# A second PSUM bank for transposes, taken from the seven of the matmul groups

## The chip, the cores and the metric

The kernel runs as one program on the 8 cores of one Trainium2 chip. Each core has its own TensorE (PE), VectorE (DVE), ScalarE (ACT), GpSimd (POOL), SyncE (SP, which here only issues DMAs) and 16 DMA engines. The cores do not exchange data; every core works on its own sequence. The time of an execution is that of the slowest core, in microseconds (us) on the device, and a kernel's time is the median of its runs.

## The reference, cut to what matters

One layer of a hybrid decoder, for one prompt of 2048 tokens and 16 short sample sequences of 4 tokens on each core, with a model width of 1024:

```python
h = rmsnorm(x, g_pre)
q, k, v, z_a, r, glu_in, z_b, g_a, g_b = split(h @ w_in)
# branch A: gated linear attention, 4 heads, dk = 128, dv = 256
log_a = log_sigmoid(r @ w_a_up + b_a_up) / 16
o, S  = gla_chunked(q, k, v, log_a, S0)          # recurrent state S per head
y_a   = (rmsnorm_head(o) * silu(z_a)) @ w_a_out
# branch B: causal depthwise convolution over 31 tokens
u     = glu_a * sigmoid(glu_g)
y_b   = (silu(layernorm(conv31(u))) * silu(z_b)) @ w_b_out
x = x + (sigmoid(g_a) * y_a + sigmoid(g_b) * y_b) @ w_o
x = x + sigmoid(x @ w_pg) * (p @ w_pe)
y = rmsnorm(x, g_final)                          # outputs: y, S and the last rows of u
```

## The kernel before, in words

The prompt is done in two halves of 1024 tokens (`hf` 0 and 1); the 64 sample tokens ride along in half 0 as columns 1024 to 1087. In half 0 a feature-major product is cut into three column blocks of 384, 352 and 352 tokens (`b` = 0, 1, 2), in half 1 into two of 512. Activations lie feature-major (`hT`, `za`, `cv`, `zb`, `mT`, `x1T`) or token-major (`vt`, `xt`).

Each engine has its own hand-written program; semaphores tie them together. An engine executes its list in order: a wait at the head holds everything behind it. The order of TensorE's work is: transposes of h and V (line 284), decays, K and Q, za, then a loop over 8 chunks `j` that I call the **glu loop**, the convolution (line 347) with the sample sequences (lines 358 and 363) between its channel groups, the gate `ga`, statistics, `ya`, `zb`, `gb` and `yb` (all line 275), then the **wo stage** (x1 = x + m @ w_o, token-major, line 284) and the **pg stage** (x1 @ w_pg on line 284 and p @ w_pe on line 576).

One iteration `j` of the glu loop, on TensorE, is: the attention product `att(j)` (line 443), the state products `dS(j)` (line 448, two banks), the gate groups `glu(j,0,b)` for all b (line 275), the transposes of the normalised output of chunk j-1 (`on_tr`, line 298), the output products `o(j)` (lines 467 and 468, two banks, kept until the next `on_tr`), then the value groups `glu(j,1,b)` for all b (line 275). Readers: ScalarE turns `glu(j,0,b)` into `sg` (line 683), copies the state (line 688), and, between the `sg` of b = 1 and of b = 2, squares o (line 694). Only two `sg` buffers exist, so the `sg` of b = 2 also waits until VectorE has used the one of b = 0. VectorE turns `att` into `attm` (line 877), `dS` into the state S (line 885), and multiplies `sg` with `glu(j,1,b)` into `ur` (line 899) and, after the last b, into `uf` (line 904), which is what releases the bank of the last value group.

Every matmul group writes one PSUM bank. Which one it gets is settled when the program is built, by a queue of free banks in the order of their release: the group takes the bank that has been in the queue longest, and TensorE first waits for the last reader of what stood there.

```python
    def take(self, pe, *group):
        i, freed = self.free.pop(0)
        if freed is not None:
            pe.wait_ge(*freed[0].ge(*freed[1:]))
        self.seen[group] = i
        return self.t[i]

    def give(self, group, sig, *event):
        self.free.append((self.seen[group], (sig,) + event))
```

Seven banks (`ps0` to `ps6`) are in that queue. The eighth, `pst`, is for transposes alone: 8 transposes of 128x128 fill it, one reader on ScalarE or VectorE copies it out, and `pt_take` makes each set of transposes wait for the reader of the set before. Transposes are those of h (`h_tr`, read on ScalarE line 596 in half 1), of the decayed keys (`kd_tr`), of the attention output (`on_tr`, read on VectorE line 863) and of x1 (`x1_tr`, read on VectorE line 1014).

In the wo stage of half 0, chunk j is: `wo(0,j)`, `wo(1,j)`, `x1_tr(j-2)`, and after j = 3, 5, 7 also `h_tr` of a chunk of half 1, whose input `hb` VectorE makes on line 791 from a row statistic of POOL. Two more, `h_tr(1,0)` and `h_tr(1,1)`, stand one behind the other just before the stage. In the pg stage, chunk j is four groups: `pg(0,j)`, `pe(0,j)`, `pg(1,j)`, `pe(1,j)`. ScalarE reads `pg` into `FT` (line 776), VectorE multiplies it with `pe` (line 1040), POOL adds it to x1 (line 1078), ScalarE squares (line 639), and VectorE scales the row (line 1030), after which it is stored. ScalarE also makes the statistic of the next half's rows there (line 592), for which a row of x must have been loaded.

Of the kernel before, what the change touches and what calls it, by code (L numbers as in the profile page):

```python
# [5 lines left out]
F32 = mybir.dt.float32  # L6
# [63 lines left out]
def build_program(known):  # L70
# [143 lines left out]
    ps = Banks([nc.alloc_psum_tensor(f"ps{i}", [128, 512], F32) for i in range(7)], known.get("banks"))  # L214
    PT = nc.alloc_psum_tensor("pst", [128, 8, 128], BF16)
# [52 lines left out]
    def pe_program(pe):  # L268
# [60 lines left out]
        def kd_tr(hf, hd):  # L329
            pe.wait_ge(*v_kdT.ge(hf, hd, len(BL[hf]) - 1))  # L330
            pt_take()
# [3 lines left out]
            pt_free.append((a_kdec, hf, hd))  # L335
# [35 lines left out]
        for hf in H:  # L371
# [44 lines left out]
            for c in range(8):  # L416
# [6 lines left out]
                if c == 1 and hf == 0:  # L423
                    pt_take()
# [3 lines left out]
                    pt_free.append((a_kdec, 0, "s"))  # L428

            def on_tr(j):  # L430
                pe.wait_ge(*a_on.ge(hf, j, 3))
                rows_tr(on[j % 2], 8, 128, g_on, (hf, j), v_og, hf, j)
                ps.give(("o", hf, j, 0), a_on, hf, j, 3)
                ps.give(("o", hf, j, 1), a_on, hf, j, 3)
# [63 lines left out]
            for c in range(8):  # L498
# [7 lines left out]
                if c == 6 and hf == 0:  # L506
                    pe.wait_ge(*a_on.ge(0, "s"))
                    rows_tr(on[0], 4, 128, g_on, (0, "s"), v_og, 0, "s")
# [76 lines left out]
    def act_program(act):  # L585
# [38 lines left out]
        def kd_copy(hf, hd):  # L624
# [3 lines left out]
            A(out=kdec[:, :, hd * 128:(hd + 1) * 128], in_=PT[:, :, :], func=AF.Copy).then_inc(*a_kdec.up(hf, hd))  # L628
# [14 lines left out]
        for hf in H:  # L643
# [23 lines left out]
            for c in range(8):  # L667
# [5 lines left out]
                if c == 1 and hf == 0:  # L673
                    act.wait_ge(*g_kdT.ge(0, "s"))
                    A(out=kdec_s[:].rearrange("p (h k) -> p h k", h=4), in_=PT[0:64, 0:4, :], func=AF.Copy).then_inc(*a_kdec.up(0, "s"))
# [108 lines left out]
    def dve_program(dve):  # L784
# [16 lines left out]
        for hf in H:  # L801
            nb, nch = len(BL[hf]), NCH[hf]
            if hf == 0:
                for j in range(nch):
                    dve.wait_ge(*g_h.ge(0, j))
                    dve.tensor_copy(out=hT[:, :, col(j)], in_=PT[:, :, 0:TS(j)]).then_inc(*v_hT.up(0, j))
# [51 lines left out]
            def og(j):  # L858
# [3 lines left out]
                for c in range(2):  # L862
                    ins = STT(out=za[:, c::2, col(j)], in0=PT[:, c::2, :], scalar=ggla[:, c:c + 1], in1=za[:, c::2, col(j)], op0=ALU.mult, op1=ALU.mult)
# [80 lines left out]
            if hf == 0:  # L944
# [321 lines left out]
    at["banks"] = ps.seen  # L1266
    return nc, at
# [85 lines left out]
```

## Time and profile before

| | |
|---|---|
| median of 3 runs | 1059.44 us (1053.88 to 1061.51) |
| profiled execution | 1060.18 us, span of the slowest core 1059.0 us |
| spans of the cores | 1049.8 to 1059.0 us |
| TensorE busy | 922.5 us, 87% of the span |
| VectorE, ScalarE, GpSimd busy | 452.9, 381.9, 143.5 us |
| mean granted TensorE clock | 0.951 (1.00 is 2.4 GHz, 0.50 is 1.2 GHz) |

TensorE works nearly all the time, but busy time is an average over stages that have different limits. What a wait costs has to be read in its own stage: in a timeline, a row gives the start, the time, the engine, the line, and in brackets how long that engine sat idle before it and what ended the idling. "pst" is the bank of the transposes, "ps" any of the others.

### The profile page before, as it was taken

What the parts mean: (1) busy time and instruction counts of PE and PEld (TensorE: products, weight loads), DVE (VectorE), ACT (ScalarE), POOL (GpSimd) and SP (SyncE); (2) the same over time, 40 slices, a digit from 0 to 9 for tenths busy, and PEclk for the clock granted to TensorE, in tenths of its full rate; (3) what the DMA queues carried; (4) which work ended last, traced back from release to release, by engine and by line L of the source; (5) the groups of instructions that cost most, each with busy time, mean ns of one, the idle gap of its engine ahead of it and who ended that gap; (6) DMA issues with size and microseconds to landing.
All of it is one profiled execution on the core that took longest, in us unless ns stands there. A gap on an engine that the chain in (4) does not pass through costs nothing.

```text
span 1059.0 us, 17667 instructions; the slowest of 8 cores (1049.8 to 1059.0 us)
## 1 busy us (share of the span) xinstructions
PE 922.5 (87%) x6229; PEld 496.3 (47%) x6229; DVE 452.9 (43%) x806; ACT 381.9 (36%) x757; POOL 143.5 (14%) x212
## 2 busy tenths in 40 slices
PE   1599999986668999999786899999995999999993
PEld 1246666653334666665342335545542444444541
DVE  3145605554425286246342424405552038244443
ACT  1253345551112355321334353346641344411242
POOL 2011001120112100010033510001110000000045
PEclk9899999996889999999897989999998999999997
DMA  9919654839997825346242254345869334454012
GB/s 188 176 53 159 135 106 90 177 62 210 238 214 247 205 46 138 62 87 146 79 80 80 100 110 80 72 87 126 168 90 199 103 63 80 80 96 106 19 45 116
DMA packets 44006, 124.83 MB, mean 118 GB/s; under 512 B 12863, under 2 KB 16080, under 8 KB 37648
## 3 DMA queue, kind: packets, MB, share of 16 engines
q0 software_dynamic: 9248, 53.36, 29.9%
q1 hardware_dynamic: 34672, 70.33, 24.6%
q8 instruction: 53, 0.87, 0.3%
q14 instruction: 33, 0.27, 0.1%
HBM read 153.71 MB, written 25.02 MB: 169 GB/s over the span
## 4 chain that ended last, share of the span: by engine, by line
PE 72%; DMA 11%; issue 5%; POOL 4%; SPq 3%; DVE 3%; ACT 1%; DVEq 0%; POOLq 0%; ACTq 0%
PE ps L275 47%; PE ps L284 12%; DMA xr<-x_p 4%; PE ps L347 3%; DMA reps<-e_d 3%; DMA rep<-u_d 2%; POOL xt L1078 2%; PE pst L298 2%; PE ps L324 2%; SPq L1164 2%; DMA vec<-vec 1%; POOL small L1062 1%; DMA S0f<-sgla 1%; DVE FT L1040 1%; SPq L1169 1%
## 5 line engine op out<-in xcount | busy, mean ns | idle before, releaser
L275 PE MATMUL ps<-hT,slab 128*128 128x512 bf16 (+2 forms) x2240 | 412.6, 343 | 2.8 <-ACT sg L683 2.1
L275 PEld LDWEIGHTS ps<-hT,slab 128*128 128x128 bf16 x2240 | 217.8, 98 | 180.5 <-issue 7.5
L347 PE MATMUL ps<-rep,wc 128*32 128x512 bf16 (+1 forms) x1024 | 75.6, 456 | 46.0 <-DMA reps<-e_d 26.5
L1052 POOL DMA_DIRECT2D slab<-wslab x48 | 28.7, 600 | 488.0 <-PE ps L275 438.9
L347 PEld LDWEIGHTS ps<-rep,wc 128*32 128x32 bf16 (+1 forms) x1024 | 35.0, 111 | 84.3 <-issue 70.2
L284 PE MATMUL ps<-slab,hT 128*128 128x512 bf16 (+1 forms) x272 | 71.3, 415 | 3.3 <-DMA slab<-wslab 3.3
L284 PE MATMUL ps<-slab,x1T 128*128 128x512 bf16 (+1 forms) x272 | 67.7, 394 | 1.7 <-DVE FT L1040 1.7
L284 PE MATMUL ps<-slab,mT 128*128 128x512 bf16 (+1 forms) x272 | 64.9, 397 | 1.9 <-DVE mT L1008 1.9
L710 ACT ACTIVATE cv<-ps,vec 128x512 bf16<-128x512 f32 (+1 forms) x40 | 23.6, 611 | 107.4 <-PE ps L347 107.4
L275 PE MATMUL ps<-zb,slab 128*128 128x512 bf16 (+2 forms) x320 | 57.8, 342 | 0.0
L275 PE MATMUL ps<-za,slab 128*128 128x512 bf16 (+2 forms) x320 | 57.4, 342 | 0.0
L1078 POOL TENSOR_TENSOR xt<-xt,FT 128x512 f32<-128x512 f32 (+1 forms) x34 | 42.4, 1266 | 86.3 <-DVE FT L1040 86.3
L936 DVE TENSOR_TENSOR sq<-cv 128x512 bf16<-128x512 bf16 (+1 forms) x40 | 16.0, 415 | 83.2 <-ACT cv L710 83.2
L1006 DVE SCALAR_TENSOR_TENSOR FT<-gT,ps 128x352 f32<-128x352 bf16 (+2 forms) x40 | 23.8, 594 | 58.9 <-PE ps L275 58.0
L298 PE MATMUL pst<-cstb,hb 128*128 128x128 bf16 (+1 forms) x136 | 12.7, 249 | 40.2 <-DVE hb L791 29.6
L284 PEld LDWEIGHTS ps<-slab,hT 128*128 128x128 bf16 (+1 forms) x272 | 26.6, 105 | 39.2 <-issue 17.2
L1060 POOL TENSOR_SCALAR small<-small 128x1 f32<-128x1 f32 (+3 forms) x51 | 12.8, 250 | 236.0 <-ACT hb L592 115.0
L634 ACT ACTIVATE x1b<-xt 128x1024 bf16<-128x1024 f32 (+1 forms) x17 | 18.0, 1056 | 72.1 <-DVE xt L1019 72.1
L755 ACT ACTIVATE gT<-ps 128x352 bf16<-128x352 f32 (+2 forms) x40 | 20.9, 522 | 62.8 <-PE ps L275 62.8
L275 PEld LDWEIGHTS ps<-zb,slab 128*128 128x128 bf16 x320 | 31.3, 98 | 25.8
L284 PEld LDWEIGHTS ps<-slab,mT 128*128 128x128 bf16 (+1 forms) x272 | 27.3, 103 | 34.3 <-issue 7.6
L275 PEld LDWEIGHTS ps<-za,slab 128*128 128x128 bf16 x320 | 31.3, 98 | 25.8
(134 smaller groups left out, 1134.1 us busy)
## 6 DMA issues: line engine op xcount, KB each, us to landing
slab<-wslab POOLq DMA_DIRECT2D x48, 1024.0 KB, 9.9
rep<-u_d SPq DMA_DIRECT2D x48, 257.8 KB, 8.4
xr<-x_p SPq DMA_DIRECT2D x16, 512.0 KB, 7.1
S0f<-sgla SPq DMA_DIRECT2D x16, 512.0 KB, 8.4
gss<-Sout SPq DMA_DIRECT2D x16, 512.0 KB, 4.8
xt<-x_p SPq DMA_DIRECT2D x16, 512.0 KB, 7.6
y_p<-xt SPq DMA_DIRECT2D x16, 512.0 KB, 2.6
rep<-u_d SPq DMA_DIRECT2D x16, 257.5 KB, 9.5
```

The source lines that it names most:

```text
L275: ins = pe.matmul(p[:, 0:n], lhsT=sl[:, k * 512 + off:k * 512 + off + 128], rhs=src[:, k, c0:c0 + n], start=(k == 0), stop=(k == 7))
L284: ins = pe.matmul(p[0:TS(j), 0:512], lhsT=src[:, k, col(j)], rhs=sl[:, k * 512:(k + 1) * 512], start=(k == 0), stop=(k == 7))
L298: ins = pe.transpose(out=PT[:, k, 0:rows], in_=src[0:rows, k * 128:(k + 1) * 128], identity=ident_b[0:rows, 0:rows])
L324: ins = pe.matmul(p[:, (j % 4) * 128:(j % 4) * 128 + TS(j)], lhsT=Lt[0:TS(j), j, hd * 128:(hd + 1) * 128], rhs=triC_s if j == 8 else triC, ...
L347: ins = pe.matmul(p[32 * i:32 * i + 32, 0:n], lhsT=w[0:rows, i * 8 + q, :], rhs=src, start=(q == 0), stop=(q == 7))
L634: A(out=x1b[j % 2][0:TS(j), :], in_=xt[j][0:TS(j), :], func=AF.Copy).then_inc(*a_x1.up(hf, j))
L710: A(out=cv[:, c, c0:c0 + n], in_=ps.of("conv", hf, c, b)[:, 0:n], func=AF.Identity, bias=bdwT[:, c:c + 1]).then_inc(*a_cv.up(hf, c, b))
L755: A(out=gT[:, c, c0:c0 + n], in_=ps.of("gb", hf, c, b)[:, 0:n], func=AF.Tanh, scale=0.5).then_inc(*a_gb.up(hf, c, b))
L1006: STT(out=f, in0=gT[:, c, c0:c0 + n], scalar=1.0, in1=ps.of("yb", hf, c, b)[:, 0:n], op0=ALU.add, op1=ALU.mult).then_inc(*v_tb.up(hf, c, b))
L1052: pool.dma_start(out=slabs[g % NB][:], in_=wslab[n]).then_inc(*e_slab[g % NB].up(hf, SLABS[n]))
L1078: pool.tensor_tensor(out=xh, in0=xh, in1=FT[(2 * j + h) % 4][0:TS(j), :], op=ALU.add).then_inc(*o_x2.up(hf, j, h))
L1164: last = sp.dma_start(out=rep[k][32 * s:32 * s + 32, :, 0:n], in_=src)
```

## The change

The queue of banks for matmul groups gets six banks instead of seven. The transposes get two banks, `pst0` and `pst1`, in a queue of their own of the same kind: a set of transposes now waits for the reader of the set before the last one. Readers take the bank that their group was given. No instruction, operand or shape is added or removed but for the bank numbers, and the order on each engine is the same.

```diff
-    ps = Banks([nc.alloc_psum_tensor(f"ps{i}", [128, 512], F32) for i in range(7)], known.get("banks"))
-    PT = nc.alloc_psum_tensor("pst", [128, 8, 128], BF16)
+    ps = Banks([nc.alloc_psum_tensor(f"ps{i}", [128, 512], F32) for i in range(6)], known.get("banks"))
+    pts = Banks([nc.alloc_psum_tensor(f"pst{i}", [128, 8, 128], BF16) for i in range(2)], known.get("tbanks"))
...
-        pt_free = []
-
-        def pt_take():
-            if pt_free:
-                pe.wait_ge(*pt_free[-1][0].ge(*pt_free[-1][1:]))
-
-        def rows_tr(src, n, rows, sig_, event, freed, *fevent):
-
-            pt_take()
+        def rows_tr(src, n, rows, group, sig_, event, freed, *fevent):
+
+            PT = pts.take(pe, *group)
             for k in range(n):
                 ins = pe.transpose(out=PT[:, k, 0:rows], in_=src[0:rows, k * 128:(k + 1) * 128], identity=ident_b[0:rows, 0:rows])
             ins.then_inc(*sig_.up(*event))
-            pt_free.append((freed,) + fevent)
+            pts.give(group, freed, *fevent)
...
-            rows_tr(hb[j % 2], 8, TS(j), g_h, (hf, j), v_hT if hf == 0 else a_hT, hf, j)
+            rows_tr(hb[j % 2], 8, TS(j), ("h", hf, j), g_h, (hf, j), v_hT if hf == 0 else a_hT, hf, j)
...
-                rows_tr(x1b[j % 2], 8, TS(j), g_x1, (hf, j), v_x1, hf, j)
+                rows_tr(x1b[j % 2], 8, TS(j), ("x1", hf, j), g_x1, (hf, j), v_x1, hf, j)
...
-            A(out=hT[:, :, col(j)], in_=PT[:, :, 0:TS(j)], func=AF.Copy).then_inc(*a_hT.up(hf, j))
+            A(out=hT[:, :, col(j)], in_=pts.of("h", hf, j)[:, :, 0:TS(j)], func=AF.Copy).then_inc(*a_hT.up(hf, j))
...
-                dve.tensor_copy(out=x1T[:, :, col(j)], in_=PT[:, :, 0:TS(j)]).then_inc(*v_x1.up(hf, j))
+                dve.tensor_copy(out=x1T[:, :, col(j)], in_=pts.of("x1", hf, j)[:, :, 0:TS(j)]).then_inc(*v_x1.up(hf, j))
```

The transposes of the keys and of the attention output, and their readers, are changed in the same way. The instructions keep their order, but the banks move, and with them what a group waits for. Three places show it. The names are the bank, then the tensors read.

**Place A.** TensorE, half 0, glu loop, iteration j = 1: the last state product, the three gate groups (b = 0, 1, 2) and the transposes behind them, before:

```order
L448 MATMUL ps6<-vt_64,kdec_71 128x256 x2
L275 MATMUL ps0<-hT_59,slab1_55 128x384 x8
L275 MATMUL ps1<-hT_59,slab1_55 128x352 x8
L275 MATMUL ps2<-hT_59,slab1_55 128x352 x8
L298 MATMUL pst<-cstb_44,on0_103 128x128 x8
```

and with the change:

```order
L442 MATMUL ps3<-vt_64,kdec_71 128x256 x2
L275 MATMUL ps4<-hT_59,slab1_55 128x384 x8
L275 MATMUL ps5<-hT_59,slab1_55 128x352 x8
L275 MATMUL ps2<-hT_59,slab1_55 128x352 x8
L292 MATMUL pst0<-cstb_44,on0_103 128x128 x8
```

The gate groups stood in ps0, ps1, ps2 and now stand in ps4, ps5, ps2.

**Place B.** TensorE, the end of the same iteration and the start of the next: the last output product, the three value groups (b = 0, 1, 2), `att(2)`, the two banks of `dS(2)`, and the first gate group of j = 2. Before:

```order
L468 MATMUL ps6<-vt_64,attm1_100 128x256
L275 MATMUL ps0<-hT_59,slab1_55 128x384 x8
L275 MATMUL ps1<-hT_59,slab1_55 128x352 x8
L275 MATMUL ps2<-hT_59,slab1_55 128x352 x8
L443 MATMUL ps4<-qt_68,kt_67 128x128 x4
L448 MATMUL ps5<-vt_64,kdec_71 128x256 x2
L448 MATMUL ps0<-vt_64,kdec_71 128x256 x2
L275 MATMUL ps1<-hT_59,slab2_56 128x384 x8
```

and with the change:

```order
L462 MATMUL ps4<-vt_64,attm1_100 128x256
L275 MATMUL ps5<-hT_59,slab1_55 128x384 x8
L275 MATMUL ps2<-hT_59,slab1_55 128x352 x8
L275 MATMUL ps0<-hT_59,slab1_55 128x352 x8
L437 MATMUL ps1<-qt_68,kt_67 128x128 x4
L442 MATMUL ps5<-vt_64,kdec_71 128x256 x2
L442 MATMUL ps2<-vt_64,kdec_71 128x256 x2
L275 MATMUL ps0<-hT_59,slab2_56 128x384 x8
```

The middle value group (b = 1) stood in ps1, where the gate group of b = 1 had been (place A); now it stands in ps2, where the gate group of b = 2 has been. The first gate group of j = 2 stood in the bank of the middle value group (ps1); now it stands in that of the last one (ps0).

**Place C.** TensorE, half 0, wo stage: `wo` of chunk 3, the transposes of x1 of chunk 1, those of h, `wo` of chunk 4, and the next transposes. Before:

```order
L284 MATMUL ps2<-slab0_54,mT_66 128x512 x8
L284 MATMUL ps5<-slab1_55,mT_66 128x512 x8
L298 MATMUL pst<-cstb_44,x1b1_124 128x128 x8
L298 MATMUL pst<-cstb_44,hb0_88 128x128 x8
L284 MATMUL ps3<-slab0_54,mT_66 128x512 x8
L284 MATMUL ps6<-slab1_55,mT_66 128x512 x8
L298 MATMUL pst<-cstb_44,x1b0_123 128x128 x8
```

and with the change:

```order
L284 MATMUL ps0<-slab0_54,mT_66 128x512 x8
L284 MATMUL ps1<-slab1_55,mT_66 128x512 x8
L292 MATMUL pst0<-cstb_44,x1b1_124 128x128 x8
L292 MATMUL pst1<-cstb_44,hb0_88 128x128 x8
L284 MATMUL ps5<-slab0_54,mT_66 128x512 x8
L284 MATMUL ps3<-slab1_55,mT_66 128x512 x8
L292 MATMUL pst0<-cstb_44,x1b0_123 128x128 x8
```

The two neighbouring sets of transposes, which shared `pst`, now stand in `pst0` and `pst1`.

## Rows read from the trace of the kernel before

**Rows 1.** The page: the chain that ended last, shares of the span by engine.

```profile
PE 72%; DMA 11%; issue 5%; POOL 4%; SPq 3%; DVE 3%; ACT 1%; DVEq 0%; POOLq 0%; ACTq 0%
```

**Rows 2.** The waits: engine line <- who ended it: us in total, times, longest.

```profile
PE pst L298 <- DVE x1T L1014: 9.4, 3, 3.1
```

**Rows 3.** The chain that ended last, in order of time: start, us, what.

```profile
177.56 3.69 PE ps L275 x24
...
226.71 3.69 PE ps L275 x24
```

**Rows 4.** Timeline of half 0, glu loop, iteration 2 and the start of 3.

```profile
182.41 2.66 PE L275 MATMUL ps<-hT,slab 128*128 128x384 bf16 x16
...
184.77 0.46 ACT L683 ACTIVATE sg<-ps 128x352 bf16<-128x352 f32 x1 [0.48 <-DVE ur L899]
...
185.38 1.35 PE L275 MATMUL ps<-hT,slab 128*128 128x352 bf16 x8 [0.31 <-ACT sg L683]
...
187.23 3.85 PE L275 MATMUL ps<-hT,slab 128*128 128x384 bf16 x24
187.28 0.21 DVE L904 SCALAR_TENSOR_TENSOR uf<-sg,ps 128x64 f32<-128x64 bf16 x1
...
188.01 1.65 DVE L885 SCALAR_TENSOR_TENSOR S<-S,Ebl,ps 128x256 f32<-128x256 f32 x4
```

**Rows 5.** Timeline of half 1, glu loop, start of iteration 1.

```profile
716.42 1.89 PE L275 MATMUL ps<-hT,slab 128*128 128x512 bf16 x8
716.64 0.18 DVE L904 SCALAR_TENSOR_TENSOR uf<-sg,ps 128x32 f32<-128x32 bf16 x1
```

**Rows 6.** Timeline of half 0, end of yb and wo stage.

```profile
489.37 0.53 DVE L1008 TENSOR_TENSOR mT<-FT,mT 128x352 bf16<-128x352 f32 x1
...
490.28 0.61 PE L298 MATMUL pst<-cstb,hb 128*128 128x128 bf16 x8 [1.26 <-ACT hT L596]
490.73 10.52 PE L284 MATMUL ps<-slab,mT 128*128 128x512 bf16 x48
...
505.51 1.28 DVE L791 SCALAR_TENSOR_TENSOR hb<-xr,small,vec 128x1024 bf16<-128x1024 f32 x1 [2.87 <-POOL small L1062]
...
508.74 1.01 PE L298 MATMUL pst<-cstb,hb 128*128 128x128 bf16 x8 [3.15 <-DVE x1T L1014]
509.55 6.08 PE L284 MATMUL ps<-slab,mT 128*128 128x512 bf16 x16
...
523.54 3.62 PE L284 MATMUL ps<-slab,mT 128*128 128x512 bf16 x16
...
535.26 5.18 PE L284 MATMUL ps<-slab,mT 128*64 128x512 bf16 x16
```

**Rows 7.** Stages of the slowest core; the fields after POOL are clock, DMA share, GB/s.

```profile
488.00:495.00 7.00, 5.74 (x40) 3.12 (x39) 3.90 (x7) 2.05 (x2) 0.53 (x1) 1.00 0.60 183
...
165.00:236.00 71.00, 68.93 (x523) 46.72 (x521) 38.15 (x80) 40.01 (x118) 11.99 (x19) 1.00 0.58 114
...
236.00:320.00 84.00, 52.85 (x856) 26.99 (x853) 34.72 (x74) 13.93 (x27) 11.29 (x11) 0.80 0.94 208
583.00:604.00 21.00, 18.57 (x85) 8.11 (x84) 9.18 (x12) 7.68 (x15) 12.46 (x16) 1.00 0.25 101
```

**Rows 8.** Timeline of half 0, pg stage.

```profile
562.22 0.96 PE L576 MATMUL ps<-wpe,pT 128*128 128x512 bf16 x2 [3.05 <-ACT FT L776]
...
574.32 1.06 ACT L592 ACTIVATE hb<-xr 128x1024 bf16<-128x1024 f32 x1 [9.81 <-DMA xr<-x_p]
...
609.32 1.06 ACT L639 ACTIVATE x1b<-xt 64x1024 bf16<-64x1024 f32 x1 [4.41 <-POOL xt L1078]
```

**Rows 9.** Timeline of half 0, sample sequences in the gate stage.

```profile
320.01 1.64 DVE L926 SCALAR_TENSOR_TENSOR Sout<-S0f,Ebl,ps 128x256 f32<-128x256 f32 x4
...
320.49 0.61 PE L363 MATMUL ps<-vt_s,kdpad 64*128 64x256 bf16 x4
...
328.84 0.41 PE L358 MATMUL ps<-S0b,qpad 128*64 128x256 bf16 x4 [2.21 <-POOL S0b L1107]
```

More of the change, by code:

```diff
@@ L330, in kd_tr @@
             pe.wait_ge(*v_kdT.ge(hf, hd, len(BL[hf]) - 1))
-            pt_take()
+            PT = pts.take(pe, "kd", hf, hd)
             for j in range(8):
@@ L334, in kd_tr @@
             ins.then_inc(*g_kdT.up(hf, hd))
-            pt_free.append((a_kdec, hf, hd))
+            pts.give(("kd", hf, hd), a_kdec, hf, hd)
         def conv(hf, c):
@@ L423, in pe_program @@
                 if c == 1 and hf == 0:
-                    pt_take()
+                    PT = pts.take(pe, "kd", 0, "s")
                     for hd in range(4):
@@ L427, in pe_program @@
                     ins.then_inc(*g_kdT.up(0, "s"))
-                    pt_free.append((a_kdec, 0, "s"))
+                    pts.give(("kd", 0, "s"), a_kdec, 0, "s")
             def on_tr(j):
                 pe.wait_ge(*a_on.ge(hf, j, 3))
-                rows_tr(on[j % 2], 8, 128, g_on, (hf, j), v_og, hf, j)
+                rows_tr(on[j % 2], 8, 128, ("on", hf, j), g_on, (hf, j), v_og, hf, j)
                 ps.give(("o", hf, j, 0), a_on, hf, j, 3)
@@ L507, in pe_program @@
                     pe.wait_ge(*a_on.ge(0, "s"))
-                    rows_tr(on[0], 4, 128, g_on, (0, "s"), v_og, 0, "s")
+                    rows_tr(on[0], 4, 128, ("on", 0, "s"), g_on, (0, "s"), v_og, 0, "s")
                     ps.give(("so", 0), a_on, 0, "s")
@@ L627, in kd_copy @@
                 act.wait_ge(*e_ext.ge())
-            A(out=kdec[:, :, hd * 128:(hd + 1) * 128], in_=PT[:, :, :], func=AF.Copy).then_inc(*a_kdec.up(hf, hd))
+            A(out=kdec[:, :, hd * 128:(hd + 1) * 128], in_=pts.of("kd", hf, hd)[:, :, :], func=AF.Copy).then_inc(*a_kdec.up(hf, hd))
         def x1_copy(hf, j):
@@ L674, in act_program @@
                     act.wait_ge(*g_kdT.ge(0, "s"))
-                    A(out=kdec_s[:].rearrange("p (h k) -> p h k", h=4), in_=PT[0:64, 0:4, :], func=AF.Copy).then_inc(*a_kdec.up(0, "s"))
+                    A(out=kdec_s[:].rearrange("p (h k) -> p h k", h=4), in_=pts.of("kd", 0, "s")[0:64, 0:4, :], func=AF.Copy).then_inc(*a_kdec.up(0, "s"))
             for j in range(8):
@@ L805, in dve_program @@
                     dve.wait_ge(*g_h.ge(0, j))
-                    dve.tensor_copy(out=hT[:, :, col(j)], in_=PT[:, :, 0:TS(j)]).then_inc(*v_hT.up(0, j))
+                    dve.tensor_copy(out=hT[:, :, col(j)], in_=pts.of("h", 0, j)[:, :, 0:TS(j)]).then_inc(*v_hT.up(0, j))
                     if j + 1 < nch:
@@ L862, in og @@
                 for c in range(2):
-                    ins = STT(out=za[:, c::2, col(j)], in0=PT[:, c::2, :], scalar=ggla[:, c:c + 1], in1=za[:, c::2, col(j)], op0=ALU.mult, op1=ALU.mult)
+                    ins = STT(out=za[:, c::2, col(j)], in0=pts.of("on", hf, j)[:, c::2, :], scalar=ggla[:, c:c + 1], in1=za[:, c::2, col(j)], op0=ALU.mult, op1=ALU.mult)
                 ins.then_inc(*v_og.up(hf, j))
@@ L949, in dve_program @@
                     for e in range(2):
-                        ins = STT(out=za[:, 2 * e + i::4, 1024:1088], in0=PT[:, i:4:2, 64 * e:64 * e + 64], scalar=ggla[:, i:i + 1], in1=za[:, 2 * e + i::4, 1024:1088],
+                        ins = STT(out=za[:, 2 * e + i::4, 1024:1088], in0=pts.of("on", 0, "s")[:, i:4:2, 64 * e:64 * e + 64], scalar=ggla[:, i:i + 1], in1=za[:, 2 * e + i::4, 1024:1088],
                                   op0=ALU.mult, op1=ALU.mult)
@@ L1266, in build_program @@
     at["banks"] = ps.seen
+    at["tbanks"] = pts.seen
     return nc, at
```

## The prediction, made before the changed kernel ran

> **What bounds the kernel now.** I read the page first, then the waits, then the chain, then timelines stage by stage. On the page, TensorE holds 72% of the chain that ended last [rows 1]. So a wait that goes from TensorE, or comes to it, counts in full where the chain runs through TensorE, and only there. The waits show what the old single transpose bank costs: three waits of 3.1 us on VectorE's copy of x1 [rows 2]. In the chain the glu loop of half 0 appears as a TensorE piece of 3.69 us per iteration (the three gate groups, 24 matmuls over 1088 columns in all); those of iterations 2 and 7 stand at 177.56 and 226.71, so an iteration takes 49.15 / 5 = 9.83 us [rows 3]. The stages say the same: TensorE is busy 68.93 of 71 us in that loop, and only 52.85 of 84 us in the convolution behind it, where the DMA engines are 94% busy [rows 7]. The glu loop is therefore the place where an added TensorE wait has no cover.
>
> **The change, part by part.** No instruction is added. There are two effects, waits that go (transposes) and waits that come (six banks in the queue instead of seven). A set of transposes never waits longer than before, since its new condition was already fulfilled under the old one. A matmul group now waits for a reader that comes one group later.
>
> *Waits that go.* Transposes on `pst` wait noticeably at four places.
>
> First, place C and its two siblings (after chunks 3, 5, 7). Before, `h_tr` started at 508.74 after 3.15 us of idling [rows 6]. With its own bank it needs only `hb`, which VectorE finishes at 505.51 + 1.28 = 506.79; with 0.15 us from an end to the start that it releases (185.23 to 185.38 in [rows 4]) 506.94. That saves 1.80 us, three times 5.4 us. About 1.3 us of idling stays each time, because `hb` is late next. By the Trainium skill (page "Perfetto Trace Analysis", section Matmuls) independent groups should rotate through different banks, so that the evacuation of one overlaps the next group's matmuls. Taken alone, that rule would take out the whole 9.4 us [rows 2], and the total below would come out 4.0 us lower, at 1061.2; the row of `hb` says that a second bank can't do that here.
>
> Second, `h_tr(1,1)` waits 1.26 us for ScalarE's copy [rows 6]. That goes, but `wo` behind it needs the last `mT`, ready at 489.37 + 0.53 = 489.90, so it starts at 490.05 instead of 490.73: 0.7 us saved.
>
> Third, the clock. After two of the three waits TensorE ran at the lower level (1.2 GHz): the next 16 matmuls took 6.08 and 5.18 us, after the other wait 3.62 [rows 6]. That is 2.46 + 1.56 = 4.0 us. After the idle 1.26 us at 490.28 the clock stayed at 1.00 [rows 7], and what stays of the three waits is about as long. So I take all 4.0 us back. Bounds: 0 and 4.0. Waits that go: 5.4 + 0.7 + 4.0 = 10.1 us.
>
> *Waits that come, glu loop of half 0.* The middle value group, b = 1, now stands in the bank of the gate group of b = 2 (places A and B) and waits for its `sg`. This `sg` is late by construction: it stands on ScalarE behind the squares of o, and needs VectorE to have used the first `sg`, thus the first value group. In iteration 2 it ends at 184.77 + 0.46 = 185.23 and the last value group, which waited for it already, started at 185.38 after 0.31 us of idling [rows 4]. The middle group now starts at 185.38 too, and the last one follows behind it. A group of 352 columns takes 352/1088 of 3.69 [rows 3] = 1.19 us. So the iteration gets 1.19 us longer. The hole is longer than the loss: the middle group started at about 182.41 + 384/1088 of 3.69 = 183.7, so that TensorE now idles about 1.5 us, and the old 0.31 us is in it.
>
> Behind this, the first gate group of the next iteration now stands in the bank of the last value group, and waits for `uf`, which ends at 187.28 + 0.21 = 187.49. With 0.15 us that is 187.64, where the group started at 187.23 [rows 4]: 0.41 us. VectorE's distance from the last value group to `uf` is the same as before. The third gate group now waits for S, which ends at 188.01 + 1.65 = 189.66 where the group started at 187.23 + 736/1088 of 3.69 = 189.73: 0.08 us short with the 0.15, and covered by the 0.41 us just added.
>
> Both happen in iterations 1 to 7, since the loop's first iteration takes banks from `za`, read long ago: 7 x (1.19 + 0.41) = 11.2 us. Bounds from both sides: nothing if everything behind had slack, 7 x (1.67 + 0.41 + 0.08) = 15.1 if no part of it overlaps (1.67 is 185.38 - 183.71).
>
> *Glu loop of half 1.* Only two blocks, so the middle-group effect is absent. The first gate group waits for `uf`: 716.64 + 0.18 + 0.15 = 716.97 against a start of 716.42 [rows 5]: 0.55 us, seven times, 3.9 us.
>
> *Does it reach the end?* The convolution behind is bound by DMAs, but each of those loads is issued when TensorE has finished an earlier channel group, so a later start shifts the whole stage; no transfer in it has a date of its own. I let all 15.1 us pass. The other bound is that the busy DMA engines [rows 7] get ahead meanwhile and give it all back.
>
> *Sample sequences.* State products of half 0 take two banks each while the output sums hold two more; with one bank fewer, a group waits for VectorE's `Sout` of the sequence before, in the gate stage 320.01 + 1.64 + 0.15 = 321.80 against a start of 320.49, so 1.3 us. Some 8 us later TensorE idles 2.21 us for a cast behind a load that was issued without regard to this group [rows 9]. I cost it at 0; without that cover it is 1.3 us.
>
> *Pg stage of half 0.* The group `pg(1,3)` used to run while ScalarE was held by the load of a row of x, and `pe(1,3)` then waited 3.05 us [rows 8]. Now `pg(1,3)` waits for the same ScalarE result, and the same happens one chunk later. TensorE falls behind by one group each time, 1.8 to 3.0 us (half of a piece of 16 matmuls at either clock [rows 6]). But the stage goes by the row statistic that waits 9.81 us for its load, and afterwards by a round of ScalarE, VectorE and POOL, whose last step waits 4.41 us for POOL [rows 8]. TensorE has that slack, so I cost it at 0. If the cover is gone, 4 us. The pg stage of half 1 ends in the same kind of round: 0.
>
> *Sum.* 1060.18 + 11.2 + 3.9 - 10.1 = 1065.2 us, 0.5% slower. The profiled execution lies 0.7 us above the median of the runs, 1059.44, which is less than the runs differ among themselves. I predict **1065 us**.
>
> **The rivals.**
>
> *Clock falls in the glu loop (slower).* The loop gets a hole of about 1.5 us and one of 0.4 us per iteration, at a granted clock of 1.00 until now [rows 7]. If the holes make it fall once per iteration, each fall costs about 2 us as in the wo stage (2.46 and 1.56 us [rows 6]): 7 x 2 = 14 us, 1079 us; it decides against "no change" from three falls on. For it: waits of 3 us do this [rows 6], and the convolution with its many waits has 0.80 [rows 7]. Against it: 1.26 us left the clock at 1.00, and the pg stage from 583 to 604 us, with small holes in every round (18.57 of 21 us busy), has 1.00 too [rows 7]. By the Trainium skill (page "TensorE: Matmul & The Clock Gate", section "A second HAM failure mode: psum-queue depth-cycling") short idle times between matmul groups that cycle through banks can be enough to make the clock swing; by that rule it would come out here, at the time just given. Chance 0.16.
>
> *The clock gain in the wo stage doesn't come.* 1.3 us of idling stays before `h_tr`, and if the clock falls all the same, 4.0 us are missing: 1069 us. Chance 0.17.
>
> *The pg stage is not covered.* TensorE falls behind twice and ScalarE then waits for it: 4 us more, 1069 us. Chance 0.08.
>
> *The glu loss is given back by the convolutions (faster).* Then 1060.2 - 10.1 = 1050 us. For it is the DMA share of 0.94; against it, that the loads are tied to TensorE's progress and that only two of them (three in half 1) are issued ahead. Chance 0.07.
>
> *The change doesn't do what it says.* The places show the banks moved and the order kept; 0.01.
>
> **How the numbers follow.** Forecast 0.51, rivals 0.16, 0.17, 0.08, 0.07, 0.01. About 1% (10.6 us) is what a measurement of this kernel tells from no change. Slower by over 1% is above 1070.0: nearly all of the clock rival, 0.15, and 0.05 from the 1069 cases with the spread of the runs, together 0.20. Faster by over 1% is below 1048.8: half of the give-back case and a little spread, 0.04. The rest is 0.76. The range holds the forecast, both 1069 cases, some of the give-back and a partial clock fall (three or four falls): 1053 to 1075. The forecast's own range is 1061 to 1069.
>
> **What would show it.** Right: in the glu loop of half 0 an iteration of 11.4 instead of 9.83 us, TensorE idling about 1.5 us before the middle value group on ScalarE's `sg`, and 0.4 us before the first gate group on `uf`; in half 1, 0.55 us on `uf`; in the wo stage `h_tr` released by `hb` instead of x1T, after about 1.3 us, and all 16-matmul pieces at 3.6 us. Wrong: a granted clock below 1.00 in the glu loop, 5 us pieces left in the wo stage, ScalarE waiting for line 284 in the pg stage, or a convolution shorter than 84 us by what the glu loop got longer.

## The result, and the profile after

| | before | after |
|---|---|---|
| median | 1061.25 us (14 runs, the first three of them those shown above) | 1066.26 us (14 runs) |
| ratio after to before | | 1.0054, 95% interval 1.0035 to 1.0072 |
| profiled execution | 1060.18 us | 1068.82 us |
| spans of the cores | 1049.8 to 1059.0 us | 1052.5 to 1067.7 us |
| TensorE busy | 922.5 us | 918.7 us |

The change makes the kernel half a per cent slower: 5.0 us between the medians, 5.7 by the ratio. The forecast was 1065 us. TensorE is even busy for 3.8 us less, and the time still grows, so the loss must sit in idle time of TensorE. Here are the page's lines of the kernel after: the busy times, the chain that ended last by engine (it answers to [rows 1]), and one group of matmuls, with its busy time, mean ns and the idle time ahead of it.

```profile
PE 918.7 (86%) x6229; PEld 492.5 (46%) x6229; DVE 453.2 (42%) x806; ACT 381.2 (36%) x757; POOL 143.3 (13%) x212
...
PE 71%; DMA 11%; issue 5%; DVE 4%; POOL 4%; SPq 2%; ACT 1%; DVEq 0%; POOLq 0%; ACTq 0%
...
L275 PE MATMUL ps<-hT,slab 128*128 128x512 bf16 (+2 forms) x2240 | 412.8, 343 | 14.9 <-ACT sg L677 10.4
```

(Lines behind the start of the kernel have a number 6 lower than before: 683 is now 677, 904 is 898, 298 is 292, 1014 is 1008.) The last line is the group of the glu products: its busy time did not move (412.6 us before), but TensorE idles 14.9 us ahead of it, where it was 2.8 us. The waits say what for, each with its total, its count and its longest:

```profile
PE pst L292 <- DVE hb L785: 32.1, 6, 16.1
...
PE ps L284 <- ACT FT L770: 13.9, 2, 7.5
...
PE ps L275 <- ACT sg L677: 10.4, 7, 1.5
...
PE ps L275 <- DVE uf L898: 4.4, 14, 0.4
...
PE ps L357 <- DVE Sout L920: 1.3, 1, 1.3
```

The wait on x1T of [rows 2], 9.4 us in three pieces, is gone from the list. Three of the waits for `hb` in the first row are what stays of it, 4.3 us together (1.46, 1.44 and 1.43 below). The third and fourth rows (`sg` and `uf`) are the two new waits: on `sg` once 1.37 and six times 1.51 us, on `uf` seven times 0.25 us in half 0 and seven times 0.39 us in half 1.

**The glu loop of half 0.** Timeline of the kernel after, iteration 3 and the start of 4 (it answers to [rows 4]: start, us, engine, line, operation, then in brackets the idle time before and its releaser):

```profile
195.80 0.56 DVE L893 SCALAR_TENSOR_TENSOR ur<-sg,ps 128x384 bf16<-128x384 bf16 x1 [0.91 <-PE ps L275]
...
196.45 0.47 ACT L677 ACTIVATE sg<-ps 128x352 bf16<-128x352 f32 x1 [0.48 <-DVE ur L893]
...
197.06 2.55 PE L275 MATMUL ps<-hT,slab 128*128 128x352 bf16 x16 [1.51 <-ACT sg L677]
...
200.15 0.21 DVE L898 SCALAR_TENSOR_TENSOR uf<-sg,ps 128x64 f32<-128x64 bf16 x1
...
200.51 3.85 PE L275 MATMUL ps<-hT,slab 128*128 128x384 bf16 x24 [0.25 <-DVE uf L898]
```

The row at 197.06 is the whole story of this loop. Before, the value groups b = 0 and 1 ran as one piece of 16 matmuls, and the last group of 8 waited 0.31 us for `sg`. Now a piece of 16 (b = 1 and 2) stands behind that same `sg`, and TensorE idles 1.51 us. Upwards one reads why `sg` can't come sooner: it waits for VectorE's `ur`, and that for the first value group. In the chain of the kernel after (start, us, what; it answers to [rows 3]) an iteration begins with a piece of 3.85 us:

```profile
177.66 3.85 PE ps L275 x24
...
189.08 3.85 PE ps L275 x24
...
234.80 3.85 PE ps L275 x24
```

From the first to the last of these are five iterations: (234.80 - 177.66) / 5 = 11.43 us each, against 9.83 before.

**Half 1.** The same chain, two successive iterations of half 1 (it answers to [rows 5]):

```profile
729.41 0.19 DVE uf L898
729.74 3.61 PE ps L275 x16
...
738.85 0.19 DVE uf L898
739.17 3.61 PE ps L275 x16
```

`uf` is now a step of the chain, ahead of each iteration. The period is 9.43 us. In the chain before the pieces of this loop stood 8.88 us apart, so 0.55 us was added each time:

```profile
725.47 3.45 PE ps L275 x16
...
734.35 3.45 PE ps L275 x16
```

The idle times in the list are 0.4 us at most: the record of a piece ends some 0.16 us after the next piece has started where nothing waits (in the wo stage below, 527.15 + 0.61 against a start at 527.60), and this overlap is lost with each new wait too.

**The wo stage of half 0.** Timeline of the kernel after (it answers to [rows 6]):

```profile
515.77 1.29 DVE L785 SCALAR_TENSOR_TENSOR hb<-xr,small,vec 128x1024 bf16<-128x1024 f32 x1 [2.87 <-POOL small L1056]
...
517.31 0.61 PE L292 MATMUL pst<-cstb,hb 128*128 128x128 bf16 x8 [1.46 <-DVE hb L785]
...
517.75 3.62 PE L284 MATMUL ps<-slab,mT 128*128 128x512 bf16 x16
...
527.15 0.61 PE L292 MATMUL pst<-cstb,hb 128*128 128x128 bf16 x8 [1.44 <-DVE hb L785]
...
527.60 3.62 PE L284 MATMUL ps<-slab,mT 128*128 128x512 bf16 x16
...
536.99 0.61 PE L292 MATMUL pst<-cstb,hb 128*128 128x128 bf16 x8 [1.43 <-DVE hb L785]
...
537.53 3.64 PE L284 MATMUL ps<-slab,mT 128*64 128x512 bf16 x16
```

Three things are to be seen. The releaser in brackets is `hb` and no longer x1T. The idle time is 1.43 to 1.46 us, where it was 3.1. And behind each of the three the 16 matmuls take 3.62 to 3.64 us, where [rows 6] had 6.08, 3.62 and 5.18. The clock is the reason, as two stretches of this kernel show, the first in the glu loop and the second in the wo stage. Behind the stretch and its length stand the busy times and counts of TensorE, its weight loads, VectorE, ScalarE and GpSimd, then the granted clock, the DMA share and GB/s.

```profile
168.00:248.00 80.00, 65.66 (x491) 43.32 (x489) 37.25 (x75) 39.14 (x113) 12.38 (x19) 1.00 0.49 94
500.00:541.00 41.00, 35.99 (x222) 18.39 (x219) 20.22 (x29) 16.19 (x19) 3.51 (x8) 1.00 0.51 123
```

The wo stage before had 0.90:

```profile
490.00:540.00 50.00, 40.32 (x223) 20.19 (x224) 19.60 (x27) 15.80 (x19) 2.98 (x7) 0.90 0.38 100
```

Cut by stage on every core, the kernels compare as follows. A stage goes from the start of its first matmul group to the start of the next stage's first. The mean is over the six cores in which each of these groups is on record. In brackets is the range over those cores. "Rest" is all that follows the convolution of half 1.

| us | glu loop, half 0 | convolution and gates, half 0 | wo stage | pg stage | glu loop, half 1 | conv., half 1 | rest |
|---|---|---|---|---|---|---|---|
| before | 77.66 | 132.5 (127.8 to 135.2) | 49.39 | 70.88 | 73.26 | 47.4 | 230.32 |
| after | 88.86 | 130.6 (124.0 to 136.0) | 40.57 | 71.18 | 77.10 | 47.8 | 230.31 |
| six banks and one | 88.87 | 132.4 (130.1 to 135.4) | 49.76 | 71.30 | 77.10 | 46.4 | 230.31 |
| four transposes in the queue of seven | 77.67 | 131.6 (127.4 to 136.6) | 40.58 | 70.58 | 73.28 | 45.7 | 230.32 |
| after, third `sg` | 77.31 | 129.2 (125.2 to 132.5) | 40.57 | 70.77 | 77.10 | 46.0 | 230.33 |
| both | 74.47 | 133.0 (127.3 to 141.7) | 40.57 | 70.81 | 73.28 | 46.3 | 230.32 |
| both, `h_tr` later | 74.47 | 129.5 | 35.99 | 70.68 | 73.26 | 45.3 | 230.30 |
| one queue of eight | 77.67 | 130.0 | 40.57 | 70.90 | 73.26 | 45.9 | 230.34 |
| one queue, third `sg`, `h_tr` later | 74.47 | 129.7 | 35.99 | 70.55 | 73.28 | 44.9 | 230.31 |

The other kernels of this table are the experiments below. Each row is one execution. The ledger of the change is in its first two rows: 88.86 - 77.66 = 11.20 us and 77.10 - 73.26 = 3.84 us lost, 49.39 - 40.57 = 8.82 us won. From the start of `ya` to the start of the wo stage, which the table leaves out, each of the six cores took 120.29 us before and 119.71 or 119.72 after, 0.58 us won. Together that is 5.6 us slower, and the ratio says 5.7. The table also leaves out the stretch ahead of the first glu loop (157.6 us before, 157.2 after) and the one between the pg stage and the second loop (95.9 in both). The convolution and gate stage of half 0 differs by 5 to 14 us among the cores of one and the same execution, so a difference of a few us between executions can't be read there. Both glu loops, the rest and, where no clock fell, the wo stage agree to 0.1 us among the cores; the pg stage to 2 or 3 us.

In some executions two or more cores had a mean granted clock below 0.94 and set the time, and as the ratios of the experiments still count some of these (5 of 14 of the kernel before in the first four experiments, 2 of 4 in the last three, 2 of 5 of six banks and one), the ratio of the medians of the others stands beside each as the **clear ratio**.

### The profile page after: what moved, and what is told of

It is laid out like the page before. It is cut to its first block, busy times and chain, and to the rows that moved or that the text cites. A ratio compares the mean times of both kernels' runs of the same rounds, so it can differ in the third digit from the quotient of the medians.

```text
span 1067.7 us, 17667 instructions; the slowest of 8 cores (1052.5 to 1067.7 us)
## 1 busy us (share of the span) xinstructions
PE 918.7 (86%) x6229; PEld 492.5 (46%) x6229; DVE 453.2 (42%) x806; ACT 381.2 (36%) x757; POOL 143.3 (13%) x212
## 4 chain that ended last, share of the span: by engine, by line
PE 71%; DMA 11%; issue 5%; DVE 4%; POOL 4%; SPq 2%; ACT 1%; DVEq 0%; POOLq 0%; ACTq 0%
PE ps L275 47%; PE ps L284 12%; DMA xr<-x_p 4%; PE ps L341 4%; DMA reps<-e_d 3%; DMA rep<-u_d 2%; POOL xt L1072 2%; PE pst L292 2%; PE ps L318 2%; DMA S0f<-sgla 1%; DMA vec<-vec 1%; POOL small L1056 1%; SPq L1158 1%; DVE FT L1034 1%; PE ps L513 1%
## 5 line engine op out<-in xcount | busy, mean ns | idle before, releaser
L275 PE MATMUL ps<-hT,slab 128*128 128x512 bf16 (+2 forms) x2240 | 412.8, 343 | 14.9 <-ACT sg L677 10.4
L275 PEld LDWEIGHTS ps<-hT,slab 128*128 128x128 bf16 x2240 | 217.0, 98 | 196.2 <-issue 23.4
L284 PE MATMUL ps<-slab,x1T 128*128 128x512 bf16 (+1 forms) x272 | 67.7, 394 | 13.9 <-ACT FT L770 13.9
L284 PE MATMUL ps<-slab,mT 128*128 128x512 bf16 (+1 forms) x272 | 60.8, 379 | 2.6 <-DVE mT L1002 2.6
L275 PE MATMUL ps<-zb,slab 128*128 128x512 bf16 (+2 forms) x320 | 57.8, 342 | 0.0
L275 PE MATMUL ps<-za,slab 128*128 128x512 bf16 (+2 forms) x320 | 57.4, 342 | 0.0
L284 PEld LDWEIGHTS ps<-slab,x1T 128*128 128x128 bf16 (+1 forms) x272 | 26.8, 101 | 46.2 <-issue 18.5
L893 DVE SCALAR_TENSOR_TENSOR ur<-sg,ps 128x352 bf16<-128x352 bf16 (+2 forms) x40 | 23.8, 594 | 52.2 <-PE ps L275 51.6
L284 PEld LDWEIGHTS ps<-slab,hT 128*128 128x128 bf16 (+1 forms) x272 | 26.5, 105 | 37.4 <-issue 15.1
L785 DVE SCALAR_TENSOR_TENSOR hb<-xr,small,vec 128x1024 bf16<-128x1024 f32 (+1 forms) x17 | 21.8, 1284 | 51.3 <-POOL small L1056 51.2
L275 PEld LDWEIGHTS ps<-za,slab 128*128 128x128 bf16 x320 | 31.3, 98 | 25.8
L275 PEld LDWEIGHTS ps<-zb,slab 128*128 128x128 bf16 x320 | 31.3, 98 | 25.8
```

What stands on the lines that cost most here:

```text
L275: ins = pe.matmul(p[:, 0:n], lhsT=sl[:, k * 512 + off:k * 512 + off + 128], rhs=src[:, k, c0:c0 + n], start=(k == 0), stop=(k == 7))
L284: ins = pe.matmul(p[0:TS(j), 0:512], lhsT=src[:, k, col(j)], rhs=sl[:, k * 512:(k + 1) * 512], start=(k == 0), stop=(k == 7))
L785: STT(out=hb[j % 2][0:TS(j), :], in0=xr[j % 3][0:TS(j), :], scalar=hrs(j)[0:TS(j), :], in1=gpre_b[0:TS(j), :], op0=ALU.mult, op1=ALU.mult) ...
L893: STT(out=ur[j % 2][:, c0:c0 + n], in0=sg[k % 2][:, 0:n], scalar=1.0, in1=p[:, 0:n], op0=ALU.add, op1=ALU.mult).then_inc(*v_u.up(hf, j, b))
```

## The experiments

My theory: the loss is that each group inherits a reader one group later, and it arises only because the queue has six banks. The gain in the wo stage is the separate bank alone. Rivals: the two effects are not separable (the transposes' own alternation costs something, or the queue with transposes in it brings the loss back in another way), the clock falls in the holes of the glu loop, the DMA-bound stages give the loss back.

### The loss alone: six banks and one

The kernel before with one bank fewer. The bank that goes stays unused.

```diff
-    ps = Banks([... for i in range(7)], known.get("banks"))
+    ps = Banks([... for i in range(6)], known.get("banks"))
```

> Six banks for the matmul groups and one for transposes (one PSUM bank unused): the loss of the change without its gain. Theory 'every added TensorE wait in the glu loops reaches the end': 7 x 1.6 + 7 x 0.55 = 15.1 us more than the kernel before, ratio 1.014, with 11.2 us between the start of the first attention product and the first convolution group in half 0 and 3.9 us in half 1, and the wo stage as in the kernel before (three waits of 3.1 us, slow pieces after some of them). Rival 'the convolutions, bound by DMAs, give it back': the glu loops longer by the same 15.1 us, but the end later by under 6 us, ratio under 1.006.

Measured: 1079.73 us, ratio 1.0162 (1.0094 to 1.0230), clear ratio 1.0132. The waits of this kernel show both new waits beside the old one:

```profile
PE ps L275 <- ACT sg L683: 10.4, 7, 1.5
...
PE pst L298 <- DVE x1T L1014: 9.4, 3, 3.1
...
PE ps L275 <- DVE uf L904: 4.4, 14, 0.4
```

The two rows of the glu loops equal those of the kernel after to the tenth, and the row of x1T equals [rows 2]. In the table both loops have the lengths of the kernel after (88.87 and 77.10) and the wo stage that of the kernel before (49.76). So the loss is 15.0 us (11.2 + 3.8), it comes from having six banks for the matmul groups in place of seven and from nothing else, and it reaches the end: the clear ratio says 14.0 us.

Its wo stage, in the timeline of this kernel, has what the kernel after no longer has, an idle time of 3.15 us and a slow piece behind it:

```profile
514.54 0.61 PE L298 MATMUL pst<-cstb,hb 128*128 128x128 bf16 x8 [3.15 <-DVE x1T L1014]
514.98 5.30 PE L284 MATMUL ps<-slab,mT 128*128 128x512 bf16 x16
```

### The gain alone: four sets of transposes in the queue of seven

The kernel before, in which `h_tr(1,1)` to `h_tr(1,4)` take a bank of the matmul groups, seen as bf16, and ScalarE reads it there. All other transposes keep `pst`.

```diff
+    bf = lambda t: t[:, :].bitcast(BF16).rearrange("p (k t) -> p k t", k=8)
...
+            if hf == 1 and 1 <= j <= 4:
+                p = bf(ps.take(pe, "h", hf, j))
+                for k in range(8):
+                    ins = pe.transpose(out=p[:, k, :], in_=hb[j % 2][:, k * 128:(k + 1) * 128], identity=ident_b)
+                ins.then_inc(*g_h.up(hf, j))
+                ps.give(("h", hf, j), a_hT, hf, j)
+                return
```

> Seven banks and pst as in the kernel before, but the four sets of h transposes that stand behind another set (h_tr(1,1) before the wo stage and the three inside it) take a bank from the queue of the matmul groups: the gain of the change without its loss. Theory: glu loops as before (no 1.5 us holes), wo stage as with the change, 10.1 us less than the kernel before (9.4 of it from the start of the wo stage on), ratio 0.9905, and no stretch at half clock in the wo stage. Rival 'the gain is only there because the other stages shifted': wo stage shorter but the end less than 4 us earlier, ratio over 0.996. Rival 'queue of seven is disturbed by the extra group': the wo groups wait for VectorE and part of the gain is lost.

Measured: 1047.69 us, ratio 0.9879 (0.9837 to 0.9922), clear ratio 0.9895. In its timeline the transposes write `ps`, wait for `hb` as in the kernel after, and the piece behind them is fast:

```profile
504.61 0.61 PE L308 MATMUL ps<-cstb,hb 128*128 128x128 bf16 x8 [1.46 <-DVE hb L800]
505.06 3.62 PE L285 MATMUL ps<-slab,mT 128*128 128x512 bf16 x16
```

The glu loops have their old lengths (77.67 and 73.28), the wo stage its new one (40.58). So the gain needs no second reserved bank, and it comes with the old order of the seven. The expected value, 0.9905, lies inside the interval, near its upper end.

### The loss of half 0 taken away in the changed kernel: a third `sg`

The kernel after. In half 0 each column block has its own `sg` buffer, and ScalarE makes the third `sg` ahead of the squares of o. Thus it no longer waits for the first value group. The diff leaves out where `sg` is used under its new index.

```diff
+    sg += [over(rT0, 42624, "sg2", [128, 512], BF16, 46720)]
+    sgb = lambda hf, j, b: sg[b] if hf == 0 else sg[(2 * j + b) % 2]
...
-                    if k >= 2:
-                        jj, bb = divmod(k - 2, nb)
+                    ago = 3 if hf == 0 else 2
+                    if k >= ago:
+                        jj, bb = divmod(k - ago, nb)
...
-                    if b == 1:
+                    if b == nb - 1:
```

> The changed kernel with a third sg buffer in half 0, and ScalarE making the sg of the third column block before the squares of o. Theory 'the middle value group waits for an sg that is late because of the squares and of the two buffers': the 1.5 us hole goes in all seven iterations, the iteration falls from 11.4 to about 9.8 us (9.35 us of work without waits and 0.41 us for uf), 11.7 us less than the changed kernel and about 6.7 us less than the kernel before, ratio to before 0.9937. Rival 'the six banks themselves limit the loop, and the next reader (S, attm) takes the place of sg': the iteration stays above 10.5 us and the ratio to before above 0.999.

Measured: 1050.51 us, ratio 0.9878 (0.9842 to 0.9915), clear ratio 0.9920. Its timeline, one iteration of half 0:

```profile
177.48 3.85 PE L277 MATMUL ps<-hT,slab 128*128 128x384 bf16 x24 [0.24 <-DVE uf L901]
...
181.48 0.46 ACT L680 ACTIVATE sg<-ps 128x352 bf16<-128x352 f32 x1 [0.42 <-PE ps L277]
...
182.48 3.85 PE L277 MATMUL ps<-hT,slab 128*128 128x384 bf16 x24
```

The three value groups are one piece of 24 with no idle time: the `sg` they wait for ended at 181.94, before they start. The wait on `sg` is gone from the list. The wait on `uf` remains and lengthens the iteration by its 0.4 us. The stage says 77.31 us, 11.55 less than the kernel after. So the middle value group's wait for `sg` is shown to be the cause of the larger part of the loss. Two things were changed at once, the number of buffers and the place of the squares; which of the two had made `sg` late is not told apart.

The whole gained more than expected: 0.9937 stood in the expectation and lies outside the interval, by about 6 us on the middle. By the clear ratio the surplus is 1.8 us. I come back to this below.

### Both: four transposes in the queue of seven, and the third `sg`

The edits of the last two experiments, on the kernel before.

> Seven banks, the four sets of h transposes in the queue of the matmul groups, and the third sg buffer. Theory: as the shared queue alone, and the old 0.3 us wait of the last value group is gone too (0.48 us from start to start, seven times): 10.1 + 3.4 = 13.5 us less than before, ratio 0.9873. If the hole in the loop was hidden by something else, it is the same as with the shared queue, 0.9905.

Measured: 1047.14 us, ratio 0.9855 (0.9803 to 0.9908), clear ratio 0.9876. The glu loop of half 0 takes 74.47 us, 3.2 less than before: 7 times the 0.31 us that the last value group idled in [rows 4] and the 0.16 us of overlap that goes with a wait (3.3 us together). The whole, against the kernel with the transposes alone, gained 2.5 us by the ratios and 2.0 us by the clear ones, less than these intervals can tell.

### One queue of eight

The kernel after, but with all eight banks in one queue. All transposes take from it too.

```diff
-    ps = Banks([... for i in range(6)], known.get("banks"))
-    pts = Banks([... for i in range(2)], known.get("tbanks"))
+    ps = Banks([... for i in range(8)], known.get("banks"))
+    bf = lambda t: t[:, :].bitcast(BF16).rearrange("p (k t) -> p k t", k=8)
+    class pts:
+        take = staticmethod(lambda pe, *group: bf(ps.take(pe, *group)))
+        give = staticmethod(ps.give)
+        of = staticmethod(lambda *group: bf(ps.of(*group)))
```

> All eight banks in one queue, for matmul groups and transposes alike, nothing reserved for either. Theory 'what costs is not one bank fewer as such, but which reader the middle value group and the first gate group inherit': with eight in one queue the groups of the glu loops inherit the same readers as in the kernel before, so both loops are as before (the 0.3 us wait of the last value group included), and the transposes in the wo stage wait for hb alone as with the change: 10.1 us less than before, ratio 0.9905, close to the shared queue of seven (0.9879 measured). Rival 'a queue in which transposes and matmul groups mix makes each wait for the slow reader of the other': waits of 1 us and more on the za or x1T copy in front of matmul groups, ratio over 0.995.

Measured: 1049.91 us, ratio 0.9869 (0.9795 to 0.9943), clear ratio 0.9911. The interval is wide. The stages are sharper: both glu loops as before (77.67 and 73.26), the wo stage as after (40.57). In its timeline the glu loop has the pattern of [rows 4] again:

```profile
181.83 2.66 PE L280 MATMUL ps<-hT,slab 128*128 128x384 bf16 x16
184.81 1.35 PE L280 MATMUL ps<-hT,slab 128*128 128x352 bf16 x8 [0.31 <-ACT sg L682]
```

The rival of the mixed queue falls: one set of transposes per iteration in the queue brings neither of the two waits back. In an iteration of half 0 the queue then serves 12 groups (att, two dS, three gates, one set of transposes, two o, three values) from eight banks, where it served 11 from seven. What costs is the division into six and two.

### `h_tr` one group later

On both the kernel with four transposes in the queue of seven and a third `sg`, and the one queue of eight with a third `sg`: the three `h_tr` of the wo stage are called between `wo(0,j)` and `wo(1,j)` of the next chunk, one group of 8 matmuls later, so that `hb` is there.

```diff
+                    if hf == 0 and h == 0 and j in (4, 6, 8):
+                        h_tr(1, j // 2)
...
-                if hf == 0 and j in (3, 5, 7):
-                    h_tr(1, (j + 1) // 2)
```

> Shared queue, third sg buffer, and the three sets of h transposes in the wo stage stand one wo group later, behind wo(0,j+1) instead of behind x1_tr. Theory 'what is left of the three waits is hb, late by 1.3 us, and a group of 1.7 us in front of the transposes covers it': the three idle times of 1.4 us in the wo stage go, 3.9 us less than without this step: 17.4 us less than before, ratio 0.9836 by the sum, 0.982 from the 0.9855 measured without it. Rival 'VectorE is the bound there, and the next wait takes the place': an idle time on x1T or xt in front of the next group and no gain against 0.9855.

> One queue of eight banks, third sg buffer, and the later h transposes. Theory: the waits of the glu loop, of the transposes and of hb are all gone, as with the shared queue of seven and these two steps: 17.4 us less than before, ratio 0.982 to 0.984. Rival: the mixed queue costs what one bank more brings, ratio above 0.986.

Measured: 1039.24 us, ratio 0.9782 (0.9725 to 0.9840), clear ratio 0.9827, and 1039.80 us, ratio 0.9783 (0.9716 to 0.9851), clear ratio 0.9829. The timeline of the first one shows the transposes with no bracket behind them, which means no idling:

```profile
497.21 1.89 PE L287 MATMUL ps<-slab,mT 128*128 128x512 bf16 x8
498.94 0.61 PE L310 MATMUL ps<-cstb,hb 128*128 128x128 bf16 x8
499.39 1.89 PE L287 MATMUL ps<-slab,mT 128*128 128x512 bf16 x8
```

The wo stage takes 35.99 us, 4.58 less than with `h_tr` in its old place. That is the three idle times, 4.33 us, and 0.25 us beside them. Both kernels are faster than the kernel before, by 2.2% by the ratios and 1.7% by the clear ones, and no difference shows between the two ways to share the banks.

## Why the prediction was right, and where it was off

**The glu loop of half 0: right.** Predicted 7 x (1.19 + 0.41) = 11.2 us, an iteration of 11.4 us and a hole of 1.5 us; measured 11.20, 11.43 and 1.51 (1.37 in the first of the seven). That the third `sg` takes 11.55 us out of the stage shows that the reader `sg` is the cause, and six banks with one transpose bank show that the number of banks is what put it there. It could be worked out to a tenth of a us because the bank queue is fixed when the program is built. The group that inherits a reader, and the end of that reader, were both readable before.

**The glu loop of half 1: right.** 3.9 us predicted, 3.84 measured, 0.55 us in each period.

**It reaches the end: right, for all that can be seen.** The stages add up to 5.6 us and the ratio says 5.7 (3.7 to 7.6). Six banks with one transpose bank lost 1.62% of 1060 us, 17 us (10 to 24), or 14.0 us by the clear ratio, for 15.0 us in the two loops. Both exclude the rival in which the convolutions give the loss back. That the DMA engines are busy for 0.94 of the time there [rows 7] did not let them get ahead.

**The clock in the glu loop: right.** In the forecast it stayed up, and the stretch from 168 to 248 us has 1.00 with its holes of 1.51 and 0.25 us, one of each per iteration. The same holds for this loop on all eight cores. The page "TensorE: Matmul & The Clock Gate" of the Trainium skill (section "A second HAM failure mode: psum-queue depth-cycling") describes a kernel in which short idle times between groups that cycle through banks made the clock swing. Here there are such holes before pieces of 16 and 24 matmuls, and the clock did not move. The measurement decides.

**The wo stage: right in mechanism, its size 0.7 us too large.** The releaser is now `hb`, as forecast. The idle time that stays is 1.43 to 1.46 us instead of 1.3: I had it from the old timeline, as the old 3.15 us less the 1.80 us saved, which is 1.35, and it came out 0.1 us longer. The start of the stage won 0.58 (0.7 forecast). The clock's 4.0 us, the disputed term, came back: no core of the kernel after has a stretch at half clock in this stage, and every core of the kernel before had 6.8 to 10.2 us of it. The sum was 10.1 us, and the mean core won 8.8 + 0.6 = 9.4. Of the 0.7 us between them the start took 0.1 and the longer idle times 0.3. What is left, 0.3 us, is the clock term: I took it from one core, whose stage lasted 50.1 us, while on four of the six cores it lasted 49.0 us, with 6.8 us at half clock instead of 10.2. On that one core the gain was 50.11 - 40.57 = 9.5 us in the stage and 0.6 at its start, together the 10.1 us forecast, and that is partly luck: its idle times went from 9.40 to 4.33 us, 0.3 less than forecast, and the rest of the stage, the clock term, gave 4.5 us instead of 4.0. I had counted only the matmuls behind a fall, but the transposes ran at the lower level too (1.01 us for eight at 508.74 in [rows 6], 0.61 now).

**The pg stage: right in the sum, though the row looks bad.** Two waits of TensorE for `FT` are now 6.34 and 7.52 us (13.9 in the list above). Before there were two as well, 3.05 us [rows 8] and 4.93 us one chunk later, which the list of waits of the kernel before shows together:

```profile
PE ps L576 <- ACT FT L776: 8.0, 2, 4.9
```

So 5.9 us of idling came in, but the stage takes 71.18 us against 70.88. The round that TensorE now waits for is one that it doesn't set, so the largest new row in the list of waits costs some 0.3 us, no more than the stage differs among the cores, while a smaller one (`uf`, 4.4) costs more than it shows: 7 x (0.41 + 0.55) = 6.7 us.

**Sample sequences: the wait came, but the 1.3 us priced for it was twice too large.** The prediction put 1.3 us at nothing because of a cover behind it. The state products do wait now (L357, one wait of 1.35 us), but before, the very next group waited for the same `Sout`, and that wait is gone. First the two rows of before, then those of the kernel after:

```profile
320.15 0.41 PE L358 MATMUL ps<-S0b,qpad 128*64 128x256 bf16 x4
...
321.80 2.55 PE L275 MATMUL ps<-hT,slab 128*128 128x352 bf16 x16 [0.70 <-DVE Sout L926]
```

```profile
326.83 0.41 PE L352 MATMUL ps<-S0b,qpad 128*64 128x256 bf16 x4
328.59 0.59 PE L357 MATMUL ps<-vt_s,kdpad 64*128 64x256 bf16 x4 [1.35 <-DVE Sout L920]
329.11 2.56 PE L275 MATMUL ps<-hT,slab 128*128 128x352 bf16 x16
```

From the first row of each to the group of L275 it is 1.65 us before and 2.28 after, so only 0.6 us is new. Whether that is covered can't be told in a stage that scatters by ten.

**What stays open.** By the ratios, all versions that are faster than the kernel before came out better than the sum of their stages' terms, by 2 to 6 us. By the clear ratios almost nothing of this surplus is left:

| | expected | ratio | clear ratio |
|---|---|---|---|
| six banks and one | 1.014 | 1.0162 | 1.0132 |
| four transposes in the queue of seven | 0.9905 | 0.9879 | 0.9895 |
| after, third `sg` | 0.9937 | 0.9878 | 0.9920 |
| both | 0.9873 | 0.9855 | 0.9876 |
| one queue of eight | 0.9905 | 0.9869 | 0.9911 |
| both, `h_tr` later | 0.9820 to 0.9836 | 0.9782 | 0.9827 |
| one queue, third `sg`, `h_tr` later | 0.982 to 0.984 | 0.9783 | 0.9829 |

No expected value is more than 1.8 us from the clear ratio. The clear ratios rest on nine executions of the kernel before in the first four rows (1055.09 to 1060.22 us) and on two in the last three, so that 1 or 2 us is not told from scatter. The stages that no edit touched differ by more than that from one profiled execution to another. In the faster kernels the two columns with the convolutions together are 0.6 to 5.2 us shorter than in the one profiled execution of the kernel before, and the stretch ahead of the first glu loop is 1.2 to 2.2 us shorter. TensorE's waits for the rows `reps` in the convolutions went from 16.9 to 30.4 us over the kernels (26.5 before), in no order with the edits. Whether there is any cause in this, or the profiled execution of before was at its long end, no run here tells.

## What to carry to other kernels

When banks come from a queue, list for each group the reader whose bank it takes. One bank fewer gives every group a reader that is one group later, and its price can be worked out beforehand from where that reader ends. Here a bank was taken from 11 groups per iteration to spare three waits elsewhere, 15.0 us lost against 9.4 won. Rather let transposes and matmuls share one queue, with a bf16 view of the same bank, than reserve banks by use: it gave the gain without the loss, about 1% faster (ratio 0.9869, clear ratio 0.9911) in place of 0.5% slower. A second buffer saves only up to the next late input. Where that is, the order of work has to move as well, which here gave 4.6 us more for two lines.

## What was not expected of the hardware

Ten idle times of 1.37 to 1.51 us, seven of them in the glu loop at one per 11.4 us and three in the wo stage, left the granted clock at 1.00 in every core. Before, three idle times of 3.1 us stood in the wo stage of each core, and behind 17 of these 24 it fell to 0.50, for 6.8 to 10.2 us in all on each core. Why it did not behind the other seven, no run here shows. I had put 0.16 and 0.17 on the smaller ones being enough in the one stage or the other. And the scatter of this kernel sits in one place: the convolution and the gates of half 0 took 124 to 142 us over the cores and kernels of the table, while both glu loops agreed to 0.1 us from core to core in every one of them.
